# A hybrid decoder layer on eight cores: B1's bias at piece 40, and cache copies of group A's stage from its 38th piece on, every third piece

## The edit

The plan asks for the bias of group B1 at piece 40 instead of piece 96. In group A's stage ScalarE issues cache copies in pieces 318 to 409 instead of 290 to 409; a big one in every third piece and a small one in every third, instead of every fourth each. That is 31 and 31 copies in the place of 30 and 30; the others follow in the merge stage as before.

```diff
@@ make_plan
     for gi in (1, 2, 3):
-        put(GROUPS[gi]["first_piece"] - 4, 9, op="BIAS", g=GROUPS[gi], t=GROUPS[gi]["tiles"][0])
+        put(40 if gi == 1 else GROUPS[gi]["first_piece"] - 4, 9, op="BIAS", g=GROUPS[gi], t=GROUPS[gi]["tiles"][0])
@@ act_attention
                 if op in ("P", "Z", "Z2"):
                     piece = st["i"]
-                    if a0 + 10 <= piece < a1 - 24:
-                        if piece % 4 == 0 and big:
+                    if a0 + 38 <= piece < a1 - 24:
+                        if piece % 3 == 0 and big:
                             bg_copy(e, big.pop(0))
-                        if piece % 4 == 2 and small:
+                        if piece % 3 == 1 and small:
                             bg_copy(e, small.pop(0))
```

## What the kernel has to compute

```python
h = x @ w_in + b_in          # split into q, k, v of A and of B0, B1, B2, gates z_a, z_b, g_a, g_b
kv_a = jnp.concatenate([cache_a, jnp.stack([ka, va], axis=2)], axis=1)
states = [kv_a[:, -ca:]]     # rows 8.. of the old cache, then the 8 new rows
for (win, dil), cache, q, k, v in zip(B_PAIRS, caches_b, qb, kb, vb):
    ...
    kv = jnp.concatenate([cache, jnp.stack([k, v], axis=2)], axis=1)
    ...
    states.append(kv[:, -cb:])
m = sigmoid(ga) * (ya @ w_br_a) + sigmoid(gb) * (yb @ w_br_b)
h = (DN_ALPHA * x + m @ w_out)      # then layer norm
```

## The kernel as it stood

| | before |
|---|---|
| time, median of 3 runs | 1928.66 us (1919.76 to 1943.69) |
| the profiled execution: time, span | 1918.98 us, 1917.1 us |
| spans of the 8 cores | 1882.0 to 1917.1 us |
| TensorE busy | 1815.9 us (95%) |
| VectorE, ScalarE, GpSimd busy | 54%, 32%, 30% |
| software-issued queue q0 / hardware queues q10, q1: share of the 16 DMA engines | 40.3% / 16.3%, 15.4% |
| cache copies issued during A's pieces | 60, from 680.5 to 982.6 us |
| cache copies in all, last one issued | 112, 1658.8 us |

### Its profile

The page is one execution under the profiler, slowest core; times in us unless marked ns, Lnnn a source line. Parts: engine busy times, 40 slices in busy tenths (PEclk is TensorE's granted clock), DMA queues, the critical chain, the costliest instruction groups (busy, mean ns, idle before and its releaser), DMA issues.

```text
span 1917.1 us, 34412 instructions; the slowest of 8 cores (1882.0 to 1917.1 us)
## 1 busy us (share of the span) xinstructions
PE 1815.9 (95%) x11498; PEld 943.5 (49%) x11498; DVE 1035.2 (54%) x1683; ACT 610.0 (32%) x928; POOL 568.9 (30%) x1206
## 2 busy tenths in 40 slices
PE   4899989999999988999998899999999999999997
PEld 1444444456665654656554444544454454434443
DVE  1445445554666535556667754444443444349877
ACT  0333332223544434555555322222222222100000
POOL 3565546654444432232232122121221212100000
PEclk9999999999999989999999999999999999999999
DMA  9998768998798899776743655475656557997722
GB/s 151 157 158 146 136 127 148 172 173 183 152 178 157 160 163 179 170 168 158 156 138 128 172 145 158 137 174 136 184 157 148 157 143 157 209 274 265 259 81 88
DMA packets 83722, 311.56 MB, mean 163 GB/s; under 512 B 22496, under 2 KB 36320, under 8 KB 74464
## 3 DMA queue, kind: packets, MB, share of 16 engines
q0 software_dynamic: 34848, 123.92, 40.3%
q10 hardware_dynamic: 3584, 89.27, 16.3%
q1 hardware_dynamic: 45120, 96.18, 15.4%
HBM read 388.80 MB, written 133.69 MB: 273 GB/s over the span
## 4 chain that ended last, share of the span: by engine, by line
PE 77%; DMA 11%; DVE 3%; ACT 3%; issue 3%; another core or an unknown queue 1%; POOL 1%; DVEq 0%; ACTq 0%; SPq 0%; POOLq 0%
PE p_acc L653 25%; PE p_g L793 15%; PE p_o L868 11%; PE p_g L816 7%; PE p_acc L675 6%; DMA yw<-wch 3%; DMA cbk<-ck_b 2%; DMA rawb<-wch 2%; PE p_g L831 2%; PE p_st L716 2%; PE p_tr L702 2%; DMA w<-w_za 1%; DMA xT<-xt 1%; DMA biasQ<-bias_b 1%
## 5 line engine op out<-in xcount | busy, mean ns | idle before, releaser
L653 PE MATMUL p_acc<-w,xT 128*128 128x512 bf16 (+1 forms) x2800 | 627.7, 372 | 34.0 <-DMA w<-w_b2kv 17.8
L653 PEld LDWEIGHTS p_acc<-w,xT 128*128 128x128 bf16 x2800 | 261.8, 98 | 299.0 <-issue 63.6
L868 PE MATMUL p_o<-wo,mT 128*128 128x512 bf16 x1088 | 237.7, 382 | 4.3 <-DVE hs L1334 4.3
L957 ACT ACTIVATE PT<-p_st 128x1024 bf16<-128x1024 f32 x165 | 168.1, 1019 | 217.4 <-PE p_st L716 109.1
L675 PE MATMUL p_acc<-xT,w 128*128 128x256 bf16 x1536 | 182.8, 275 | 0.0
L1090 DVE TENSOR_TENSOR PT<-PT,maskt 128x1024 bf16<-128x1024 bf16 x165 | 120.8, 733 | 113.1 <-ACT PT L957 109.8
L793 PE MATMUL p_g<-xx,ct 128*128 128x512 bf16 x768 | 176.2, 379 | 0.4 <-DVE gb_t L1308 0.3
L868 PEld LDWEIGHTS p_o<-wo,mT 128*128 128x128 bf16 x1088 | 107.0, 98 | 134.8 <-issue 8.1
L1487 POOL TENSOR_TENSOR mo<-ga_t,gb_t 128x512 bf16<-128x512 f32 x64 | 83.1, 1302 | 303.4 <-DVE gb_t L1308 268.6
L675 PEld LDWEIGHTS p_acc<-xT,w 128*128 128x128 bf16 x1536 | 147.3, 99 | 24.4 <-issue 6.2
L793 PEld LDWEIGHTS p_g<-xx,ct 128*128 128x128 bf16 x768 | 74.9, 98 | 92.0 <-issue 2.3
(11 more groups left out here) (157 smaller groups left out, 2505.9 us busy)
## 6 DMA issues: line engine op xcount, KB each, us to landing
sst_b<-cache_b ACTq DMA_DIRECT2D x64, 1020.0 KB, 8.4
xT<-xt POOLq DMA_DIRECT2D x73, 512.0 KB, 10.4
hs<-xo SPq DMA_DIRECT2D x17, 1024.0 KB, 8.6
cbk<-ck_b POOLq DMA_DIRECT2D x16, 1024.0 KB, 10.9
y<-hs SPq DMA_DIRECT2D x16, 1024.0 KB, 8.6
sst_b<-cache_b ACTq DMA_DIRECT2D x16, 1008.0 KB, 7.9
xs<-xT SPq DMA_DIRECT2D x17, 512.0 KB, 8.7
xT<-xs SPq DMA_DIRECT2D x17, 512.0 KB, 8.8
```

The costliest lines, as they stand in the source:

```text
L653: mm = e.matmul(p_acc[st["bank"]][:, 0:st["w"]], lhsT=xT[n % 4][:, k, :], rhs=wslot[st["slot"]][:, k, 0:st["w"]], start=(k == 0), stop=(k ...
L868: mm = e.matmul(po[b][:], lhsT=mT[n % 2][:, k, tl * 128:(tl + 1) * 128], rhs=wo[cg][:, k, :], start=(k == 0), stop=(k == 15))
L957: e.activation(out=PT[st["u"] % 2][:], in_=p_st[:], func=AF.Exp, scale=SCALE).then_inc(exped, 1)
```

## Forecast, written ahead of the run

The prediction took TensorE to bound the kernel where the change acts, with holes only from late loads. Its terms, -7 (bias) -6 -5 -3 +4 = -17 us from 1928.66 us, gave 1912 us, between 1894 and 1930 us.

## On the chip

The kernel now needs 2.0% more time.

The changed kernel took 1963.98 us (median of 5 runs), the kernel before 1925.94 us (5 runs). The ratio is 1.0204 with a 95% interval of 1.0155 to 1.0253: slower by about 2%, and whether by more or less than 2% stays open. The forecast was 1912 us.

The account below looks back on a forecast made before the run.

Parts of the forecast that it names:

- what is given back: From 750 to 983 us, copies a third denser make later loads slip; charged 4 us.
- The place of the copies: First copy moves from 680.5 to about 750 us; two late-load waits lose 6 and 5 us, recovered clock 3 us.
- The way to the other side: Denser copies push DMA share to 0.9 or more, two or three 8 us stalls; about 1936 us; slower by over 2%: 0.03.
- The bias: B1's bias asked for some 56 pieces earlier; TensorE's 7.4 us wait behind kT goes, counted as 7 us.

## Looking back

### Why the prediction was wrong

The main cause of the slowdown is the rate of the big cache copies in group A's stage: one of 1 MB every third piece instead of every fourth. It raised the DMA share from 0.70 to 0.89 and held up every other transfer, so that TensorE of the slowest core was busy for 207.00 us of the 250 from 750 to 1000 us instead of 234.80. Two kernels with that rate, one with the copies begun at the group's 10th piece and one with the small copies thinned out, showed the same (198.87 and 206.00 us busy; ratios 1.0243 and 1.0112). All three kernels with the big copies at every fourth piece from the 38th had 241.6 us busy or more. That much is shown. Not shown is why one core then lost another 18.2 us in the merge stage.

- **The step that failed: what is given back, "there is room, and I charge 4 us".** The prediction read a DMA share of 0.75, with TensorE at 96.46 of 100 us, as room for copies a third denser, and charged 4 us for later loads that slip. They cost 27.8 us of TensorE between 750 and 1000 us, and the clock there, which the prediction had only rising, fell from 0.98 to 0.92. The share was an average over bursts: in slices of 6.25 us, 12 of 40 were full before and 13 were at 4 tenths or less, and with the new rate 21 were full and 4 were that low. The copies' engine time went from 48.8% to 71.1% of the stretch, and the reloads of input tiles from 7.7 to 40.5 us to landing. A row of the kernel before hinted at it: a big copy landed after 8.7 us, while a piece takes 2.5 us (302 us for 120 of them), so that one came every 10 us before and would come every 7.5 us now.
- **A rule that bears on it.** The Trainium skill states in "DMA: Bandwidth & Descriptors", "Issuing engines are not separate DMA queues", that transfers started by different engines end up on the same 16 DMA engines and interleave. The trace agrees: copies issued by ScalarE slowed loads of GpSimd (4.6 to 25.3 us) and of SyncE (7.7 to 40.5 us).
- **The place of the copies.** The prediction had it that a later start frees the loads of the gate weights and of a cache block and wins 14 us at TensorE. This was right as a mechanism. In the changed kernel it shows from 640 to 750 us, with 104.74 us busy on the slowest core instead of 95.94 and a clock of 0.98 instead of 0.94. The wait behind a cache block didn't go, but it was the new rate that kept it: TensorE waited 12.5 us for such blocks from 750 to 1000 us, 7.7 us before, and not at all there with the old rate from the same piece. With that old rate the slowest core gained 8.6 us of TensorE in the first stretch and 6.8 us in the second, together 15.4 us. The gain in the first stretch is only on the slower core of each pair, as the others had 102.04 to 104.12 us busy there before. With the old rate at the new place, the merge stage as before and 15 copies left out, the kernel took 1899.95 us, 1.2% less than the kernel before.
- **The way to the other side.** The prediction named it, a share of 0.9 and loads as late as the two before, and gave slower by over 2% a chance of 0.03. The mechanism and the share (0.89) were right. Its price, about 1936 us, was too small: it is three stalls of 8 us set against the 17 us of gain, while two or three such stalls "more than is won", as the text has it, would be 1945 to 1953 us. And it counted only loads. The largest single stop, 22.4 us, came from a store: VectorE could not reuse its output tile until 128 KB had left it, 66.4 us after the store was issued, and TensorE stood two steps behind.
- **The bias.** The prediction counted 7 us for asking B1's bias earlier. The 7.4 us stall did go, and alone the change measured 0.9998 (0.998 to 1.0015). A late input tile took its place, 5.5 us on the slowest core with the bias moved alone and 4.6 us in the changed kernel. That the earlier bias transfer itself made this tile late fits the traces, but no run separates the two.
- **The merge stage.** It was not in the forecast. The slowest core, core 4, lost 18.2 us from 1100 to 1350 us, 9.1 us of it in longer waits for late merge weights; six of the eight cores lost little there (246 us busy or more). Its copies are issued as before, and in the kernel before one core also had only 238.87 us busy there. How sensitive the stage is was shown by one more copy with each second item: 229.15 us busy of 250, at a DMA share of 0.65. Why core 4 lost there in the changed kernel was not tried and stays open. It matters, as the other seven cores ended at 1934.6 us or earlier.

So of 1912 us forecast and 1963.98 us measured, the mis-sized term is what is given back: 4 us charged, 27.8 us in A's stage. The 18.2 us in the merge stage had no term at all. Both are figures of the slowest core.

### What to carry to other kernels

Before background copies are made denser, look at the DMA share in short slices and not at its mean: 0.75 looked like room, and the slices were full or nearly empty in turn. Set the time that one copy takes to land beside the interval at which they will come. Here it was 8.7 us against 7.5 us, a sign of danger but not a threshold: only two intervals were run, and with big copies every 10 us and denser small ones they landed after a median of 11.1 us while TensorE was busy for 241.62 of 250 us. Take the same look at every stage that would get the rest, since one copy more with each second item of the merge left TensorE busy for 229.15 us of 250, where the kernel before had 248.30. And follow late stores as well as late loads, as a buffer that cannot be reused stops the engine that fills it, and through it the others.

### What the hardware showed that was not expected

- The price of a copied byte is not constant. From 750 to 1000 us the copies took 122 us of the 16 engines for 29.25 MB before (48.8% of 250 us, 4.2 us per MB) and 178 us for 34.72 MB after (71.1%, 5.1 us per MB). The shares are packet times, which include waiting. Whether the packets waited for the core's DMA engines or for the memory, which the other cores load at the same time, no run separates.
- Issuing can be held up too. A SyncE transfer instruction for `xT<-xs`, whose median is 327 ns, took 15.5 us at 869 us in the changed kernel; the longest on that core before was 2.5 us.
- In each of the pairs 0/1, 2/3, 4/5 and 6/7 one core was some 30 us slower than the other in the kernel before: 1, 2, 5 and 6 had 1911.2 to 1917.1 us, the others 1882.0 to 1885.7 us. In the profiled run of the bias alone it was again one of each pair, now 1, 2, 4 and 7 (1915.8 to 1925.2 us against 1885.2 to 1897.9 us). The slow ones are those that lost time from 640 to 750 us, with 94.89 to 97.63 us busy there before, the others 102.04 to 104.12: three of them waited 6.5 to 8.7 us for za, core 6 longer for cache blocks. The Trainium skill states in "HBM Reference", in its opening line, that the memory is shared between pairs of cores; these spans fit that, but no run here tests it.
